# Reading gates and convolution rows back by own tile, and measuring attention rows behind the copies of turned probabilities

## The chip, the cores and the metric

The kernel runs on all 8 cores of one Trainium2 chip, each core with the same program on its own rows. A run's time is the device time, in microseconds, of the slowest core. TensorE (PE in the rows) multiplies, VectorE (DVE) and ScalarE (ACT) do the elementwise work, GpSimd (POOL) a few tiny operations, and SyncE (SP) issues nearly all DMAs, in order, on one queue.

## The reference

A residual block of 2048 tokens and 1024 channels. A convolution branch and a differential-attention branch work on the same normalised input; each is multiplied by a sigmoid gate, the sum goes through one output projection, a norm and the residual add. Cut to what matters here:

```python
y_c = conv_branch(u_c, z_c, ...)                      # convolution branch, (2048, 1024)
p = softmax(sc)                                       # two maps per head
p = p[:, :, 0] - lam * p[:, :, 1]                     # their difference weights the values
o = einsum('bhqs,bshv->bqhv', p, v)
o = rmsnorm(o, sub_g) * (1.0 - lambda_init)           # a norm of each head's rows
y_a = (o * silu(z_a)) @ w_attn_proj
gates = sigmoid(g.reshape(B, S, 2, D_MODEL))
mixed = gates[:, :, 0] * y_c + gates[:, :, 1] * y_a
out = mixed @ w_out
x = x + rmsnorm(out, norm_post_g)
```

## The kernel before

Each core owns two tiles of 128 rows (`OWN = 2`). Up to about 300 us it projects the inputs, runs the convolution branch and computes keys and values of all 2048 tokens; the gates of the attention branch (`gate_spill[2]`, `gate_spill[3]`, one for each half of the 1024 channels) and the gated convolution rows (`conv_spill`) are written to DRAM on the way. Nothing of the change lies in that part.

Then come 8 attention steps `s` (two own tiles, four heads; steps 0, 1, 4, 5 are tile 0 with 1024 keys, the others tile 1 with 2048). The work of a step is spread over the engines by hand-written loops, one for each engine, that wait on semaphores:

- TensorE computes the scores of step s (L1910), turns the probabilities of step s - 2 by transposes against the identity (L1768, jobs `p_t`) and multiplies them with the values (L1930, job `pv`).
- VectorE adds the distance bias and takes the row maximum (L1311), negates it (L1320), later forms the probabilities of step s - 1 from both exponential maps (L1341, `subtract_maps`), scales the finished rows of step s - 3 (L1349, `gate_out`) and takes the low halves of split late weights (L1139).
- ScalarE computes the exponentials (L958, `exps`), copies turned probabilities out of PSUM (L968, `copy_probs`), measures the sum of squares of the finished rows of step s - 3 (L975, `measure_out`), and takes the high halves of the late weights (L996).
- GpSimd turns each measure into 1/rms in three tiny operations: `o_eps` (L1097), `o_var` (L1100), `o_rstd` (L1103). `gate_out` waits for the last.

In steps 4 and 5 (`COPIES_BETWEEN`) the copies stand between the exponentials of the two maps.

The late weights (`w_late`, 12 pieces of 512 KB: 4 of the attention projection, 8 of the output projection, pieces 4 to 11) come by DMA during the steps (L672) and are split into a high part by ScalarE and a low part by VectorE. After the last scores have left PSUM, SP reads the gates back (L686, `gate_back`, it lies where the distances lay) and, when the probabilities of step 6 are turned, the convolution rows (L692, `conv_back`).

The end runs, for each own tile i: attention projection `ya`, two halves; `mix(i, half)` on VectorE (L1372: times the gate; L1375: plus the convolution rows); transposes `m_t` of the mixed rows on TensorE (L1768); their split (`split_mixed`: L985 on ScalarE, L1139 on VectorE); the output projection (L1695); squares, gain, residual. In VectorE's loop `mix(0, 0)` waits for both gates and for `conv_back` of tile 0, and stands behind `gate_out(6)` and the low parts of late pieces 6 and 7. In ScalarE's loop the high parts of late pieces 10 and 11 stand ahead of `split_mixed(0)`.

Of the kernel before, what the change touches and what calls it, by code (L numbers as in the profile page):

```python
# [24 lines left out]
BANK = 512  # L25
# [4 lines left out]
OWN = 2  # L30
# [12 lines left out]
LATE_CHUNKS = 4 + KD  # L43
# [209 lines left out]
def program(nc, ctx, dram):  # L253
# [124 lines left out]
    for s in range(STEPS):  # L378
        n = key_blocks(s) * BANK
# [17 lines left out]
    gate_back = mem.at("gate_back", distance_at, [P, OWN, D_MODEL])  # L397
    conv_back = mem.at("conv_back", r0 + 32 * KB, [P, OWN, D_MODEL])
# [10 lines left out]
    def sem(name):  # L409
        return ctx.enter_context(nc.semaphore(name))  # L410
# [36 lines left out]
    late_hi_ready, late_lo_ready = sem("late_hi_ready"), sem("late_lo_ready")  # L447
    post_g_loaded, gate_back_loaded = sem("post_g_loaded"), sem("gate_back_loaded")
    conv_back_loaded, x_own_loaded = [sem(f"conv_back_loaded{i}") for i in range(OWN)], sem("x_own_loaded")
# [66 lines left out]
    def _(sp):  # L516
# [162 lines left out]

        for n in range(6, LATE_CHUNKS):  # L680
            load_late(n)
        for job in scores_of(STEPS - 1):
            wait_drained(sp, job)
        for n in range(2):
            sp.wait_ge(gate_spilled[2 + n], 16)
            sp.dma_start(gate_back[:, :, n * BANK:(n + 1) * BANK], dram["gate_spill"][2 + n])\  # L686
                .then_inc(gate_back_loaded, 16)

        wait_filled(sp, ("p_t", STEPS - 2, key_blocks(STEPS - 2) - 1))
        sp.wait_ge(conv_spilled, 16)  # L690
        for i in range(OWN):
            sp.dma_start(conv_back[:, i, :], dram["conv_spill"][:, i, :]).then_inc(conv_back_loaded[i], 16)  # L692

# [10 lines left out]
    def _(act):  # L704
# [299 lines left out]
        for s in range(2, STEPS):  # L1004
            exps(s - 1, (0,))
            if s not in COPIES_BETWEEN:
                exps(s - 1, (1,))
            if s >= 3:
                measure_out(s - 3)
            copy_probs(s - 2)  # L1010
            if s in COPIES_BETWEEN:
                exps(s - 1, (1,))
            if s + 2 < STEPS:
                split_query(s + 2)
            for n in LATE_IN_STEP.get(s, ()):
                split_late(n)
# [120 lines left out]
    def _(dve):  # L1137
# [513 lines left out]
        split_late(7)  # L1651
        dve.wait_ge(gate_back_loaded, 32)
        dve.wait_ge(conv_back_loaded[0], 16)
# [7 lines left out]
        gate_out(STEPS - 1)  # L1661
        split_attention(1)
        dve.wait_ge(conv_back_loaded[1], 16)
        mix(1, 0)
# [409 lines left out]
```

## Time and profile before

| | |
|---|---|
| time of 3 runs | 413.55 us median, 413.54 to 413.99 |
| the profiled execution | 414.09 us, span of its slowest core (core 4) 412.3 us |
| spans of the 8 cores | 409.5 to 412.3 us |
| busy, core 4 | PE 394.5 us (96%), DVE 280.3 (68%), ACT 196.4 (48%), POOL 59.6 (14%) |
| granted TensorE clock | 0.996 to 0.998 of full speed |
| chain that ended last | PE 82%, DVE 5%, issue 5%, ACT 4%, DMA 3%, POOL 1% |

All rows below are of core 4, the slowest, where nothing else is said. A timeline row gives start, length, engine, line, operation, output and inputs, and in brackets how long the engine stood idle before it and what ended that. "issue" there means that no instruction of the profile ended the idle time (it can be a DMA's landing). "DMA to landing" runs from the issue on SP to the moment the data are there.

### The profile page before, as it was taken

The page shows a single profiled execution, that of the slowest core. Times are in us where ns is not written, and L with a number is a line of the kernel's source. Part 1 is how long each engine was busy: PE and PEld are TensorE (multiplying, and loading weights), DVE is VectorE, ACT ScalarE, POOL GpSimd, SP SyncE. Part 2 cuts the span into 40 slices and gives each one's busy share as a digit, 9 for nine tenths or more (in the row PEclk, how much of TensorE's full clock was granted, in tenths as well). Part 3 has the DMA queues.
Part 4 walks back from the last instruction along what each step waited for, and adds up shares of the span by engine and source line. Part 5 has one row for each costly group of instructions (what it writes and reads, how often), then busy time and mean ns, then how long its engine had stood idle before and what let it go on. Part 6 is the DMA issues. An engine that isn't in the chain of part 4 may idle for free.

```text
span 412.3 us, 5344 instructions; the slowest of 8 cores (409.5 to 412.3 us)
## 1 busy us (share of the span) xinstructions
PE 394.5 (96%) x2007; PEld 333.2 (81%) x2007; DVE 280.3 (68%) x469; ACT 196.4 (48%) x298; POOL 59.6 (14%) x109
## 2 busy tenths in 40 slices
PE   1999999999999999999999999999999989998994
PEld 1999987888887888888888888888888779797783
DVE  1887977999999729837224162267468989988342
ACT  4857946717664563274044341022044986964120
POOL 0030203602011200300021010200110131322000
PEclk9999999999999999999999999999999999999998
DMA  7999944556798695100484402000110420692011
GB/s 182 309 285 325 349 133 147 209 147 179 273 284 252 243 299 186 53 0 0 105 303 156 172 7 103 6 19 2 51 52 3 163 91 0 205 295 95 21 51 51
DMA packets 18113, 59.85 MB, mean 145 GB/s; under 512 B 1948, under 2 KB 2600, under 8 KB 17960
## 3 DMA queue, kind: packets, MB, share of 16 engines
q1 hardware_dynamic: 17368, 58.21, 43.5%
q10 hardware_dynamic: 720, 1.30, 1.3%
q8 instruction: 16, 0.26, 0.3%
q14 instruction: 9, 0.07, 0.1%
HBM read 55.31 MB, written 4.20 MB: 144 GB/s over the span
## 4 chain that ended last, share of the span: by engine, by line
PE 82%; DVE 5%; issue 5%; ACT 4%; DMA 3%; POOL 1%; SPq 0%; DVEq 0%; POOLq 0%; ACTq 0%
PE banks L1695 54%; PE banks L1798 16%; PE banks L1724 4%; PE banks L1910 3%; PE banks L1768 3%; DVE scores L1311 2%; DMA conv_back<-conv_spill 2%; DMA own_all<-own_first 2%; PE banks L1930 1%; ACT scores L958 1%; DVE probs L1341 1%; DVE late_lo L1139 1%; ACT probs_t L968 1%; ACT late_hi L996 0%; POOL o_rstd L1103 0%
## 5 line engine op out<-in xcount | busy, mean ns | idle before, releaser
L1695 PE MATMUL banks<-kv_hi,x_parts 128*128 128x512 f32 x320 | 99.0, 390 | 0.0
L1695 PEld LDWEIGHTS banks<-kv_hi,x_parts 128*128 128x128 f32 x320 | 59.7, 188 | 12.2
L1695 PE MATMUL banks<-kv_lo,x_parts 128*128 128x512 f32 x160 | 62.3, 389 | 0.0
L1798 PE MATMUL banks<-x_parts,kv_hi 128*128 128x512 f32 x192 | 59.5, 391 | 0.0
L1220 DVE SCALAR_TENSOR_TENSOR conv_out<-conv_in,small,conv_out 128x256 f32<-128x256 f32 x120 | 49.0, 478 | 0.0
L1139 DVE TENSOR_TENSOR w_lo<-w_raw,w_hi 128x1024 fp32r<-128x1024 f32 x36 | 43.2, 1220 | 7.3 <-ACT w_hi L729 7.2
L729 ACT CAST w_hi<-w_raw 128x1024 fp32r<-128x1024 f32 x35 | 36.3, 1049 | 19.7 <-DMA w_raw<-w_early 19.4
L1798 PEld LDWEIGHTS banks<-x_parts,kv_hi 128*128 128x128 f32 x192 | 35.7, 188 | 7.5
L1695 PE MATMUL banks<-w_hi,own_hi 128*128 128x512 f32 x96 | 38.1, 397 | 0.0
L1695 PE MATMUL banks<-w_lo,own_hi 128*128 128x512 f32 x96 | 37.8, 394 | 0.0
L1695 PE MATMUL banks<-w_hi,own_lo 128*128 128x512 f32 x96 | 37.8, 394 | 0.0
L1798 PE MATMUL banks<-x_parts,kv_lo 128*128 128x512 f32 x96 | 37.4, 389 | 0.0
L1139 DVE TENSOR_TENSOR x_parts<-x_raw,x_parts 128x1024 fp32r<-128x1024 f32 x16 | 19.3, 1222 | 23.6 <-ACT x_parts L744 23.6
L1695 PEld LDWEIGHTS banks<-kv_lo,x_parts 128*128 128x128 f32 x160 | 30.0, 188 | 6.3
L802 ACT CAST keys<-k_rows 64x512 fp32r<-64x512 f32 x24 | 14.9, 619 | 36.4 <-DVE k_rows L1282 36.1
L1061 POOL TENSOR_SCALAR mean_sq<-ssq 128x1 f32<-128x1 f32 x16 | 9.7, 607 | 150.4 <-ACT rows_early L749 91.1
L1232 DVE TENSOR_SCALAR values<-banks,value_scale 128x512 f32<-128x512 f32 x16 | 12.0, 749 | 27.0 <-PE banks L1695 17.0
L958 ACT ACTIVATE scores<-scores,neg_max 128x1024 f32<-128x1024 f32 (+1 forms) x16 | 25.2, 1578 | 6.1 <-DVE neg_max L1320 6.1
L744 ACT CAST x_parts<-x_raw 128x1024 fp32r<-128x1024 f32 x16 | 16.8, 1049 | 21.9 <-DMA x_raw<-x_cols 21.9
L1910 PE MATMUL banks<-keys,q_parts 128*128 128x512 f32 x96 | 25.8, 406 | 0.3 <-DVE row_max L1311 0.2
L1291 DVE TENSOR_TENSOR keys<-k_rows,keys 64x512 fp32r<-64x512 f32 x24 | 16.5, 686 | 12.4 <-ACT keys L802 12.1
L1930 PE MATMUL banks<-values,probs_t 128*128 128x128 f32 x192 | 23.1, 275 | 0.0
(180 smaller groups left out, 715.6 us busy)
## 6 DMA issues: line engine op xcount, KB each, us to landing
w_raw<-w_early SPq DMA_DIRECT2D x35, 512.0 KB, 5.8
x_raw<-x_cols SPq DMA_DIRECT2D x16, 512.0 KB, 4.8
late_raw<-w_late SPq DMA_DIRECT2D x12, 512.0 KB, 4.8
kv_raw<-w_early SPq DMA_DIRECT2D x8, 512.0 KB, 15.0
rows_early<-x_rows SPq DMA_DIRECT2D x8, 512.0 KB, 6.1
rows_late<-x_rows SPq DMA_DIRECT2D x8, 512.0 KB, 6.2
b_raw<-w_early SPq DMA_DIRECT2D x4, 512.0 KB, 16.4
gate_spill<-gate_piece SPq DMA_DIRECT2D x4, 512.0 KB, 5.5
```

What stands on the lines that cost most here:

```text
L729: nc.scalar.copy(w_hi[slot][:, :], w_raw[slot][:, :]).then_inc(w_hi_ready, 1)
L744: nc.scalar.copy(x_high(t), x_raw[SLOT[t]][:, :, :]).then_inc(x_hi_ready, 1)
L802: nc.scalar.copy(keys[rows, h, m, group_columns(g)], k_rows[rows, n % 2, :]).then_inc(kt_hi_ready, 1)
L958: nc.scalar.activation(row, row, ACT.Exp, bias=neg_max[:, s % 2, m:m + 1], scale=slope(step_head(s)), accum_out=row_sum[:, s, m:m + 1]).th ...
L1139: nc.vector.tensor_tensor(out, raw, high.bitcast(F32), ALU.subtract).then_inc(signal, 1)
L1220: nc.vector.scalar_tensor_tensor(out=dst, in0=src, scalar=taps[:, c, tap:tap + 1], in1=dst, op0=ALU.mult, op1=ALU.add).then_inc(conv_step, 1)
L1291: done = nc.vector.tensor_tensor(keys[low, h, m, group_columns(g)], k_rows[high, n % 2, :], keys[high, h, m, group_columns(g)].bitcast(F32 ...
L1695: done = nc.tensor.matmul(out, a, w, start=first and part == 0, stop=last and part == 2)
L1724: done = nc.tensor.matmul(outs[c], wl if part == 2 else wh, own_lo[:, k, :] if part == 1 else own_hi[:, k, :], start=k == 0 and part == 0, ...
L1798: done = nc.tensor.matmul(out.rearrange("p (a b n) -> p a b n", a=2, b=2), w[:, k, cols], x, start=k == 0 and part == 0, stop=k == KD - 1 ...
L1910: done = nc.tensor.matmul(out[:, half * BANK:(half + 1) * BANK], q_parts[:, s % 2, m, part, :], keys[:, step_head(s), m, block * BANK:(blo ...
L1930: done = nc.tensor.matmul(out[:, 0:P], probs_t[s][:, k, :], values[:, k, step_head(s) * P:(step_head(s) + 1) * P], start=k == 0, stop=k == ...
```

## The change

Two edits. On SP, the gates are no longer read back by channel halves for both tiles but by own tile, in four DMAs of 256 KB in place of two of 512 KB; the gates and the convolution rows of tile 0 are issued ahead of late pieces 10 and 11, those of tile 1 behind them. `mix(0, ...)` waits for the gates of tile 0 alone. On ScalarE, in steps 3 to 7, `measure_out(s - 3)` stands behind `copy_probs(s - 2)` and no longer ahead of it.

```diff
-    post_g_loaded, gate_back_loaded = sem("post_g_loaded"), sem("gate_back_loaded")
+    post_g_loaded, gate_back_loaded = sem("post_g_loaded"), [sem(f"gate_back_loaded{i}") for i in range(OWN)]
...
-        for n in range(6, LATE_CHUNKS):
+        def load_back(i):
+            for n in range(2):
+                sp.dma_start(gate_back[:, i, n * BANK:(n + 1) * BANK], dram["gate_spill"][2 + n, :, i, :])\
+                    .then_inc(gate_back_loaded[i], 16)
+            sp.dma_start(conv_back[:, i, :], dram["conv_spill"][:, i, :]).then_inc(conv_back_loaded[i], 16)
+
+        for n in range(6, LATE_CHUNKS - 2):
             load_late(n)
         for job in scores_of(STEPS - 1):
             wait_drained(sp, job)
         for n in range(2):
             sp.wait_ge(gate_spilled[2 + n], 16)
-            sp.dma_start(gate_back[:, :, n * BANK:(n + 1) * BANK], dram["gate_spill"][2 + n])\
-                .then_inc(gate_back_loaded, 16)
-
         wait_filled(sp, ("p_t", STEPS - 2, key_blocks(STEPS - 2) - 1))
         sp.wait_ge(conv_spilled, 16)
-        for i in range(OWN):
-            sp.dma_start(conv_back[:, i, :], dram["conv_spill"][:, i, :]).then_inc(conv_back_loaded[i], 16)
+        load_back(0)
+        for n in range(LATE_CHUNKS - 2, LATE_CHUNKS):
+            load_late(n)
+        load_back(1)
...
             if s not in COPIES_BETWEEN:
                 exps(s - 1, (1,))
+            copy_probs(s - 2)
             if s >= 3:
                 measure_out(s - 3)
-            copy_probs(s - 2)
             if s in COPIES_BETWEEN:
                 exps(s - 1, (1,))
...
-        dve.wait_ge(gate_back_loaded, 32)
+        dve.wait_ge(gate_back_loaded[0], 32)
         dve.wait_ge(conv_back_loaded[0], 16)
         mix(0, 0)
...
         split_attention(1)
+        dve.wait_ge(gate_back_loaded[1], 32)
         dve.wait_ge(conv_back_loaded[1], 16)
         mix(1, 0)
```

SP's queue near the end, before (the number behind `late_raw` is the piece):

```order
L672 DMA late_raw9_202<-w_late 128x1024
L672 DMA late_raw10_203<-w_late 128x1024
L672 DMA late_raw11_204<-w_late 128x1024
L686 DMA gate_back_209<-gate_spill 128x2x512 x2
L692 DMA conv_back_210<-conv_spill 128x1024 x2
L695 DMA x_own_211<-own_rows 128x2x1024
```

And the same place now:

```order
L672 DMA late_raw9_202<-w_late 128x1024
L682 DMA gate_back_209<-gate_spill 128x512 x2
L684 DMA conv_back_210<-conv_spill 128x1024
L672 DMA late_raw10_203<-w_late 128x1024
L672 DMA late_raw11_204<-w_late 128x1024
L682 DMA gate_back_209<-gate_spill 128x512 x2
L684 DMA conv_back_210<-conv_spill 128x1024
L700 DMA x_own_211<-own_rows 128x2x1024
```

Late pieces 10 and 11 went from ahead of all read-backs to behind those of tile 0.

ScalarE in step 5, before (`probs_t3` are the turned probabilities of step 3; the ACTIVATE that writes `o_ssq` is the measure of step 2's rows):

```order
L996 CAST late_hi4_173<-late_raw4_197 128x1024
L958 ACTIVATE scores_152,row_sum_69<-scores_152,neg_max_68 128x1024
L975 ACTIVATE banks,o_ssq_71<-banks 128x128
L968 COPY probs_t3_160<-banks 128x512 x4
L958 ACTIVATE scores_152,row_sum_69<-scores_152,neg_max_68 128x1024
L951 CAST q_parts_92<-banks 128x2x128
```

And now:

```order
L1001 CAST late_hi4_173<-late_raw4_197 128x1024
L963 ACTIVATE scores_152,row_sum_69<-scores_152,neg_max_68 128x1024
L973 COPY probs_t3_160<-banks 128x512 x4
L980 ACTIVATE banks,o_ssq_71<-banks 128x128
L963 ACTIVATE scores_152,row_sum_69<-scores_152,neg_max_68 128x1024
L956 CAST q_parts_92<-banks 128x2x128
```

The measure passed four copies and now stands right ahead of the second map's exponential; steps 3, 4, 6 and 7 move in the same way.

## Rows read from the trace of the kernel before

**Rows 1.** Spans of the cores (core, span, mean granted TensorE clock):

```profile
core 4: 412.3 us, clock 0.996
core 7: 411.5 us, clock 0.998
```

**Rows 2.** Chain of waits, core 4 (start us, length us, what):

```profile
362.46 6.77 DMA conv_back<-conv_spill
```

**Rows 3.** Timeline, VectorE, core 4 (start, length, [idle before <- what ended it]):

```profile
372.41 0.69 DVE L1372 TENSOR_TENSOR mixed<-banks,gate_back 128x512 f32<-128x512 f32 x1 [0.92 <-issue]
```

**Rows 4.** Timeline, TensorE, core 4, the waits of the end:

```profile
373.88 0.66 PE L1768 MATMUL banks<-ident,mixed 128*128 128x128 f32 x4 [0.74 <-DVE mixed L1375]
375.21 0.65 PE L1768 MATMUL banks<-ident,mixed 128*128 128x128 f32 x4 [0.67 <-DVE mixed L1375]
...
377.41 0.47 PE L1695 MATMUL banks<-late_hi,mixed_hi 128*128 128x512 f32 x1
```

**Rows 5.** Timeline, VectorE, cores 1 and 7, the same first mix:

```profile
369.77 0.69 DVE L1372 TENSOR_TENSOR mixed<-banks,gate_back 128x512 f32<-128x512 f32 x1 [0.36 <-issue]
371.87 0.69 DVE L1372 TENSOR_TENSOR mixed<-banks,gate_back 128x512 f32<-128x512 f32 x1
```

**Rows 6.** Timeline of SP's queue, core 4 (both gate issues merged):

```profile
361.17 1.19 SPq L686 DMA_DIRECT2D gate_back<-gate_spill  x2
```

**Rows 7.** Tiles conv_back, then late_raw, core 4, from 285 us on:

```profile
DMA to landing us min/median/max: 9.9/10.1/10.3
DMA to landing us min/median/max: 3.2/4.8/7.7
```

**Rows 8.** Windows, core 4 (busy by engine, clock, DMA share, GB/s last):

```profile
358.00:372.00 14.00, 13.61 (x98) 12.31 (x97) 12.10 (x18) 10.46 (x18) 3.51 (x7) 1.00 0.96 295
```

**Rows 9.** Timeline, ScalarE, core 4, the end:

```profile
372.05 2.02 ACT L996 CAST late_hi<-late_raw 128x1024 fp32r<-128x1024 f32 x2
374.58 0.58 ACT L985 CAST mixed_hi<-banks 128x512 fp32r<-128x512 f32 x1 [0.50 <-PE banks L1768]
```

**Rows 10.** Timeline, ScalarE, core 4, steps 4 and 5:

```profile
329.52 0.26 ACT L975 ACTIVATE banks<-banks 128x128 f32<-128x128 f32 x1
...
329.80 1.05 ACT L968 COPY probs_t<-banks 128x512 f32<-128x512 f32 x2
...
336.49 0.27 ACT L975 ACTIVATE banks<-banks 128x128 f32<-128x128 f32 x1
...
340.33 1.16 ACT L958 ACTIVATE scores<-scores,neg_max 128x1024 f32<-128x1024 f32 x1
```

**Rows 11.** Timeline, GpSimd, core 4:

```profile
336.97 1.26 POOL L1097 TENSOR_SCALAR o_eps<-row_sum,lam 128x1 f32<-128x1 f32 x1 [5.62 <-ACT banks L975]
...
338.69 0.55 POOL L1103 TENSOR_TENSOR o_rstd<-o_var,minus_half 128x1 f32<-128x1 f32 x1
...
355.17 0.34 POOL L1097 TENSOR_SCALAR o_eps<-row_sum,lam 128x1 f32<-128x1 f32 x1 [8.39 <-ACT banks L975]
...
356.83 1.40 POOL L1103 TENSOR_TENSOR o_rstd<-o_var,minus_half 128x1 f32<-128x1 f32 x1
```

**Rows 12.** Timeline, VectorE, core 4, steps 5 to 7:

```profile
340.35 1.22 DVE L1139 TENSOR_TENSOR late_lo<-late_raw,late_hi 128x1024 fp32r<-128x1024 f32 x1
...
342.01 0.34 DVE L1349 SCALAR_TENSOR_TENSOR attn_gate<-banks,o_rstd,attn_gate 128x128 f32<-128x128 f32 x1
...
345.17 1.23 DVE L1311 CUSTOM_DVE_ANT_0 scores<-banks,distance 128x1024 f32<-128x1024 f32 x1 [0.16 <-PE banks L1910]
...
347.89 1.28 DVE L1311 CUSTOM_DVE_ANT_0 scores<-banks,distance,row_max 128x1024 f32<-128x1024 f32 x1 [0.35 <-PE banks L1910]
...
355.33 2.49 DVE L1341 SCALAR_TENSOR_TENSOR probs<-scores,coef 128x1024 f32<-128x1024 f32 x2
358.26 0.35 DVE L1349 SCALAR_TENSOR_TENSOR attn_gate<-banks,o_rstd,attn_gate 128x128 f32<-128x128 f32 x1 [0.44 <-POOL o_rstd L1103]
...
362.38 0.69 DVE L1355 CAST attn_hi<-banks 128x512 fp32r<-128x512 f32 x1 [1.03 <-PE banks L1768]
```

## The prediction, made before the changed kernel ran

> **What bounds the kernel now.** I read the spans of the cores first. Core 4 ends last at 412.3 us, core 7 0.8 us earlier [rows 1]; the profiled execution took 414.09 us, so some 1.8 us lie outside the span, and it is 0.54 us above the median of the runs, 413.55. Half a us is thus what this kernel varies by on its own, and the change must be weighed against that: 0.2%, what a measurement of it can tell from no change, is 0.83 us.
>
> The chain of waits comes next. Near the end it leaves the engines for one piece: a DMA that reads the convolution rows back, issued at 362.46 [rows 2]. The timeline of VectorE shows what it holds up. The first mix of tile 0 starts at 372.41 after 0.92 us of idle time that no instruction ended [rows 3]. The landing time of that DMA, 9.9 to 10.3 us after issue [rows 7], gives 362.46 + 9.9 = 372.36, which is that start. VectorE was free at 371.49.
>
> TensorE waits for the mix twice: 0.74 us before the first transposes of the mixed rows, 0.67 us before the second, and begins the output projection at 377.41 [rows 4]. From there on its timeline shows hardly a gap to the end, so what the first mix gains, the end gains, as long as nothing else is late.
>
> Is it so on every core? No. On core 1 the idle time before the same mix is 0.36 us, and core 7, the second slowest, shows none: VectorE's own work ends last there [rows 5]. The metric is the slowest core, so core 7 caps the gain.
>
> **The read-backs.** SP issues the first gate when the last scores have left PSUM, at 361.17, and needs 1.19 us for two issues [rows 6]. Up to there the queue carries late pieces 8 to 11. In the 14 us from 358 to 372 the DMA engines are 96% busy and move 295 GB/s [rows 8]: that is 4.1 MB, the eight transfers of 512 KB (four late pieces, two gates, two halves of the convolution rows), and the convolution rows of tile 0 come last but one. So the landing at 372.4 is a matter of bytes queued ahead, not of a late issue.
>
> After the change, 0.5 MiB of gates and 0.5 MiB of convolution rows go into a queue that holds no late piece 10 or 11. A late piece of 512 KB lands at the earliest 3.2 us after issue [rows 7]; its bytes take 0.52 MB / 295 GB/s = 1.8 us, so 1.4 us are fixed. The 1.05 MB ahead of tile 0's mix take 3.6 + 1.4 = 5.0 us, plus one gate issue of 0.6 us: they land near 361.2 + 5.6 = 366.8. If they took the full 10.3 us of the slowest row they would land at 371.5, just when VectorE is free. Either way the 0.92 us go. What is late next is VectorE itself, whose work reaches back without a gap.
>
> The two added issues cost SP about 1.2 us, and the four DMAs carry the same bytes. Nobody waits for SP there: own rows of x follow, which are read at the very end.
>
> What is moved back are late pieces 10 and 11, issued behind three others of about 0.6 us each, near 363.0 and 363.5. Four half-MiB transfers stand before the end of piece 11: 2.1 MB / 295 GB/s + 1.4 = 8.5 us from 361.2, so about 370; by the worst landing, 363.5 + 10.3, it is 373.8. ScalarE takes their high parts at 372.05, in 2.02 us [rows 9], ahead of the split of the mixed rows (0.58 us for the first half). By the first number nothing waits. By the second ScalarE starts piece 11 at 373.8, ends at 374.8, splits to 375.4, and VectorE's low half takes about as long again: 376.0. TensorE then wants the split rows at 377.41 - 0.9 = 376.5 [rows 4]. So even the worst row leaves 0.5 us; from a landing at 374.3 on there is loss. Tile 1's gates and rows, another MiB, land near 373 and are read only after the output projection of tile 0.
>
> Value of this part on core 4: -0.92 us. On core 1 -0.36, on core 7 0.
>
> **The measures.** In step 4 the measure at 329.52 is followed at once by two copies of 1.05 us [rows 10]. These copies start 0.28 us earlier, the measure fills the same place behind the four copies, and the second exponential starts as before. TensorE's transposes come 0.28 us earlier and then wait that much longer for the next probabilities, which hang on that exponential. Value 0. In steps 3 and 6 the measure's reader, the gate on VectorE, stands behind two or more score operations that end later than the delayed measure is through GpSimd: value 0; without that cover the 1.05 us of two copies would be the price.
>
> In step 5 the measure at 336.49 ran inside a wait for TensorE. Behind the copies it stands directly in front of the second exponential, now at 340.33 [rows 10], and pushes it by 0.28 us. Worse is its reader. GpSimd begins 0.48 us after a measure begins (336.97 against 336.49) [rows 10, 11], so it begins at 340.81, while VectorE takes the low part of a late piece, 340.35 to 341.57 [rows 12]. How GpSimd fares beside such work two rows show: `o_rstd` takes 0.55 us at 338.69 but 1.40 us at 356.83, where it ends at 358.23, 0.4 us behind a pair of VectorE operations that read two on-chip tiles (355.33 to 357.82) [rows 11, 12].
>
> The Trainium skill says this too, in "SBUF — State Buffer", section "Who interferes with whom": a VectorE instruction with two SBUF inputs and a GpSimd instruction that reads SBUF share a read port, and the one that issues second is blocked until the first is done. The trace agrees, with 1.40 us against 0.55; by that rule this edit costs time, without it the edit would be free.
>
> Held so, `o_eps` ends near 341.9. From the end of `o_eps` to the end of `o_rstd` pass 339.24 - 338.23 = 1.0 us [rows 11]; the gate of step 2's rows starts near 342.9 and not at 342.01. VectorE is 0.8 to 0.9 us later. It had 0.16 us of idle time before the first score of step 6 and 0.35 us before the third [rows 12]; 0.3 to 0.4 us remain and go on to the exponentials of step 6, for which ScalarE, VectorE and TensorE all wait. Not held, GpSimd is through at 342.2, the gate starts 0.28 us late with the exponential, and the idle times swallow it: 0. I take the held case, +0.3.
>
> In step 7 the gate of step 4's rows waits for GpSimd already, 0.44 us [rows 12]. The measure comes two copies later, 1.05 us, so `o_eps` starts at 356.2 instead of 355.17, in the middle of the pair. One of the three operations can slip in between the two, as happened before; then `o_rstd` ends near 358.7 and VectorE is 0.4 us later, or 0.9 us if GpSimd is held through both. Queued behind that gate are two score operations, the gate of step 5 and the last exponentials. VectorE idles 1.03 us at 362.38 for the transposes of tile 0's rows [rows 12], and these stand behind other TensorE work, so 0.4 is hidden; of 0.9 some 0.3 would not be, since those transposes need the gate of step 5. I take 0, with 0.3 as the upper bound.
>
> Bounds of this part: 0 to +0.6, value +0.3. A gain I exclude: no wait of TensorE at the end hangs on the copies alone.
>
> **The sum.** Against the profiled execution: core 4 -0.92 + 0.3 = 411.7, core 7 +0.3 = 411.8, so the slowest goes from 412.3 to 411.8 and the execution from 414.09 to 413.6. At the median run the slowest core's wait isn't known; between 0 and 0.92 I take core 1's 0.36. Then 413.55 - 0.36 + 0.3 = 413.5. That is my forecast: no difference that can be told.
>
> **The rivals.**
>
> *The landing wait is the slowest core's in every run, and the measures are free.* For it: the slowest core is just the one with the longest wait. Against it: core 7, 0.8 us behind with no wait. It gives 413.55 - 0.92 = 412.6, faster.
>
> *Late piece 11 becomes what ScalarE waits for.* Place: its high part, ahead of the split of tile 0's mixed rows. It decides from a landing at 374.3 on, and each us beyond costs one us. For it: the 10.3 us of the slowest landing lead to within 0.5 us of it, and all cores now ask for the same bytes in one burst. Against it: the queue ahead of piece 11 is 1.5 MiB, less than before the convolution rows. One us beyond, and no gain left from a core like 7, gives 413.55 + 0.3 + 1.0 = 414.8 at worst, 414.2 if half of it is met.
>
> *GpSimd is held longer in both steps.* +0.6 and only 0.36 back: 413.8, the same by the bound.
>
> *The change doesn't move TensorE:* if the slowest core of a run is one like core 7, where VectorE's own work and not the landing ends last [rows 5], only the +0.3 is seen: 413.85.
>
> **How the numbers follow.** Forecast 0.50, with a range of its own of 413.0 to 413.9. First rival 0.20, late piece 0.10, GpSimd 0.10, no move 0.10. Faster than 412.72: the first rival, less a little, 0.18. Slower than 414.38: most of the late piece and some of the two others, 0.13. Within: 0.69. The range goes from 412.6, the first rival, to 414.3, short of the late piece at its worst.
>
> **What would show it.** In the changed profile the first mix should have no idle time of the kind "issue" on any core, and the landing of tile 0's convolution rows lie under 7 us from issue. TensorE's first wait for the mix should vanish and the second stay near 0.6. `o_eps` of step 5 should take over 0.9 us and the gate behind it start 0.8 us later against the exponential. Wrong would be: ScalarE idle until late pieces 10 or 11 land; step 5's `o_eps` at 0.34 us; or a gap of TensorE before the output projection.

## The result, and the profile after

The changed kernel takes 415.11 us (median of 7 runs, 414.67 to 416.16) against 413.59 us of the kernel before on the same chip (median of 7): a ratio of 1.0038, with a 95% interval of 1.0026 to 1.0050. That is 1.5 us slower, or 1.1 to 2.1 by the interval, where the prediction had 413.5 and a range up to 414.3. The profiled execution took 415.09 us. One of the seven executions before was a slow one (461.08 us), which the ratio leaves out.

The spans come first, as in [rows 1]. The slowest of the cores after:

```profile
core 5: 413.3 us, clock 0.996
```

The granted clock is 0.996 as before, so the loss is not one of TensorE's speed. Busy time of the engines, of the page's first part (before: PE 394.5, DVE 280.3, ACT 196.4, POOL 59.6):

```profile
PE 395.6 (96%) x2007; PEld 333.7 (81%) x2007; DVE 280.4 (68%) x469; ACT 196.3 (48%) x298; POOL 66.3 (16%) x109
```

Three engines do what they did; GpSimd alone is busier, by 6.7 us, with the same number of operations. As a total that misleads: most of it lies in the first 200 us, which the change doesn't touch, and the kernel with the read-backs alone (below) has 65.4 us and no loss. Only the windows of the last stretch, before (core 4) and after (core 5), bear on the change, with 1.2 us more on GpSimd (columns as in [rows 8]; GpSimd is the fifth engine):

```profile
300.00:415.00 115.00, 103.19 (x604) 86.64 (x602) 81.51 (x139) 59.24 (x103) 18.67 (x34) 0.98 0.27 90
```

```profile
300.00:415.00 115.00, 104.62 (x608) 87.45 (x606) 82.36 (x139) 59.47 (x103) 19.84 (x34) 0.98 0.28 92
```

How long an engine is busy thus doesn't tell; where it is busy, and who waits, does.

The spans on their own can't say where 1.5 us went, since the cores of one execution start their attention steps 2.53 us (before) and 3.25 us (after) apart. Of the 1.0 us between the slowest spans before and after, 0.88 is such a later start. So I count from a fixed point: the start of the first `attn_gate` operation on VectorE, step 0's rows (326.91 us on core 4 before, 327.79 on core 5 after). Start of later operations from there, in us:

| | gate, rows of step 2 | step 3 | step 4 | step 6 | first mix of tile 0 |
|---|---|---|---|---|---|
| before, all cores | 15.10 | 23.85 | 31.35 | 41.97 | 44.49 on three cores that do not wait for the landing, 44.8 to 44.9 on four, 45.50 on core 4 |
| after, all cores | 15.94 | 24.36 | 32.50 | 43.29 | 45.83 |
| difference | +0.84 | +0.51 | +1.15 | +1.32 | +1.34 to +0.33 |

On each kernel the cores agree within 0.06 us up to the gate of step 6. The loss thus arises in the attention steps, in three jumps: +0.84, of which 0.33 are given back; +0.64 at the gate of step 4; +0.17 more at that of step 6. The output projection begins at 50.8 to 50.9 after, and at 49.5 to 50.5 before.

The marks do not give the whole 1.5 us. At the mix, at the start of the projection and at the last residual operation the mean of the eight cores is 1.0 us later, since five cores waited for the landing before and had part of the delay already. That lies just under the measured interval. The rest would have to come from how late the slowest core of a run starts, which varies by itself.

The jumps in the rows. VectorE after, core 5, which answer to [rows 12] and [rows 3]:

```profile
341.26 1.22 DVE L1144 TENSOR_TENSOR late_lo<-late_raw,late_hi 128x1024 fp32r<-128x1024 f32 x1
...
343.73 0.35 DVE L1354 SCALAR_TENSOR_TENSOR attn_gate<-banks,o_rstd,attn_gate 128x128 f32<-128x128 f32 x1 [0.46 <-POOL o_rstd L1108]
...
349.28 1.28 DVE L1316 CUSTOM_DVE_ANT_0 scores<-banks,distance,row_max 128x1024 f32<-128x1024 f32 x1 [0.25 <-PE banks L1916]
...
356.72 2.49 DVE L1346 SCALAR_TENSOR_TENSOR probs<-scores,coef 128x1024 f32<-128x1024 f32 x2
360.29 0.35 DVE L1354 SCALAR_TENSOR_TENSOR attn_gate<-banks,o_rstd,attn_gate 128x128 f32<-128x128 f32 x1 [1.08 <-POOL o_rstd L1108]
...
364.05 0.69 DVE L1360 CAST attn_hi<-banks 128x512 fp32r<-128x512 f32 x1 [0.67 <-PE banks L1774]
...
368.15 2.49 DVE L1346 SCALAR_TENSOR_TENSOR probs<-scores,coef 128x1024 f32<-128x1024 f32 x2
371.08 0.35 DVE L1354 SCALAR_TENSOR_TENSOR attn_gate<-banks,o_rstd,attn_gate 128x128 f32<-128x128 f32 x1 [0.45 <-POOL o_rstd L1108]
...
373.62 0.69 DVE L1377 TENSOR_TENSOR mixed<-banks,gate_back 128x512 f32<-128x512 f32 x1
```

The gates of steps 2, 4 and 6 wait for GpSimd: 0.46, 1.08 and 0.45 us, where before only that of step 4 waited, 0.44 us. The mix at the end waits for nothing. What GpSimd does in these three places, core 5 after, against [rows 11]:

```profile
341.74 0.96 POOL L1102 TENSOR_SCALAR o_eps<-row_sum,lam 128x1 f32<-128x1 f32 x1 [6.14 <-ACT banks L980]
...
357.52 1.74 POOL L1102 TENSOR_SCALAR o_eps<-row_sum,lam 128x1 f32<-128x1 f32 x1 [7.34 <-ACT banks L980]
...
367.88 0.34 POOL L1102 TENSOR_SCALAR o_eps<-row_sum,lam 128x1 f32<-128x1 f32 x1 [6.30 <-ACT banks L980]
368.32 1.24 POOL L1105 TENSOR_SCALAR o_var<-o_ssq,o_eps 128x1 f32<-128x1 f32 x1
369.65 1.40 POOL L1108 TENSOR_TENSOR o_rstd<-o_var,minus_half 128x1 f32<-128x1 f32 x1
```

And the last of them, the chain for the rows of step 6, in the kernel before (core 4):

```profile
365.85 0.42 POOL L1097 TENSOR_SCALAR o_eps<-row_sum,lam 128x1 f32<-128x1 f32 x1 [6.21 <-ACT banks L975]
366.38 0.26 POOL L1100 TENSOR_SCALAR o_var<-o_ssq,o_eps 128x1 f32<-128x1 f32 x1
366.73 1.45 POOL L1103 TENSOR_TENSOR o_rstd<-o_var,minus_half 128x1 f32<-128x1 f32 x1
```

In these rows each operation that starts beside a VectorE operation with two on-chip inputs is held till about that one's end, or longer: `o_eps` at 341.74 till 342.70, with `late_lo` ending at 342.48; `o_eps` at 357.52 till 359.26, through *both* operations of the pair, which ends at 359.21. Before, two of the three operations for step 6's rows were through by 366.64, about when the pair started (366.48), and only `o_rstd` was held, by the first of the pair alone (till 368.18); the gate at 368.88 found it done. After, `o_var` is caught by the first and `o_rstd` by the second, till 371.05, and the gate waits.

TensorE's waits for the mix, core 5 after, against [rows 4]:

```profile
375.09 0.66 PE L1774 MATMUL banks<-ident,mixed 128*128 128x128 f32 x4 [0.27 <-DVE mixed L1380]
376.41 0.66 PE L1774 MATMUL banks<-ident,mixed 128*128 128x128 f32 x4 [0.67 <-DVE mixed L1380]
```

The first fell from 0.74 to 0.27 against core 4, the second stayed. On the other cores the first wait is new or longer: all eight have 0.27 to 0.29 after, while six of the cores before show none and core 1 had 0.18. The read-backs themselves: landing of tile 0's convolution rows after their issue at 364.1, then of late pieces 10 and 11, and the DMA traffic while they wait and while they move (windows as in [rows 8]):

```profile
DMA to landing us min/median/max: 8.6/8.6/8.6
DMA to landing us min/median/max: 9.4/9.7/10.1
363.00:365.50 2.50, 2.43 (x22) 2.24 (x21) 1.79 (x7) 2.09 (x3) 0.00 (x0) 1.00 0.08 13
366.00:372.00 6.00, 6.00 (x33) 5.02 (x32) 5.48 (x8) 3.86 (x7) 2.98 (x3) 1.00 0.87 196
```

### The profile page after: what moved, and what is told of

Read it like the earlier page. It is cut to its first block, busy times and chain, and to the rows that moved or that the text cites. A ratio compares the mean times of both kernels' runs of the same rounds, so it can differ in the third digit from the quotient of the medians.

```text
span 413.3 us, 5347 instructions; the slowest of 8 cores (410.0 to 413.3 us)
## 1 busy us (share of the span) xinstructions
PE 395.6 (96%) x2007; PEld 333.7 (81%) x2007; DVE 280.4 (68%) x469; ACT 196.3 (48%) x298; POOL 66.3 (16%) x109
## 4 chain that ended last, share of the span: by engine, by line
PE 77%; DVE 6%; DMA 5%; ACT 5%; issue 4%; POOL 1%; SPq 0%; DVEq 0%; POOLq 0%; ACTq 0%
PE banks L1701 51%; PE banks L1804 16%; PE banks L1730 4%; PE banks L1916 3%; PE banks L1774 2%; DMA conv_back<-conv_spill 2%; DVE scores L1316 2%; DMA w_raw<-w_early 2%; ACT scores L963 2%; DMA own_all<-own_first 2%; ACT probs_t L973 1%; DVE w_lo L1144 1%; DVE probs L1346 1%; DVE conv_out L1225 1%; POOL o_eps L1102 1%
## 5 line engine op out<-in xcount | busy, mean ns | idle before, releaser
L1144 DVE TENSOR_TENSOR w_lo<-w_raw,w_hi 128x1024 fp32r<-128x1024 f32 x36 | 43.3, 1222 | 8.4 <-ACT w_hi L734 8.3
L1066 POOL TENSOR_SCALAR mean_sq<-ssq 128x1 f32<-128x1 f32 x16 | 13.2, 823 | 146.9 <-ACT rows_early L754 88.3
```

The costliest lines, as they stand in the source:

```text
L1144: nc.vector.tensor_tensor(out, raw, high.bitcast(F32), ALU.subtract).then_inc(signal, 1)
```

## The experiments

Each kernel computes the full reference. Times are ratios to the kernel before on the same chip; a ratio carries 0.15 to 0.25% either way, some 0.6 to 1.0 us. Where less than that matters I use the marks of the table above, which repeat to 0.1 us on the eight cores of an execution as long as no core waits for a landing.

There is a third measure, the mean span of the eight cores, over the same runs as the ratio. The time goes by the slowest core, which in one kernel's runs lies 1.4 us above that mean and in another's 2.9, by who starts late; the mean evens this out. Its differences to the kernel before, each with two standard errors, stand beside the ratios below. For the changed kernel it is 411.75 us; in the experiments' runs of the kernel before it lies between 410.66 and 410.85, so that its difference is about +1.0.

**1. Which of the two edits costs the time.** The read-backs alone (the changed kernel with the measure back in its old place):

```diff
-            copy_probs(s - 2)
             if s >= 3:
                 measure_out(s - 3)
+            copy_probs(s - 2)
```

> The read-backs in the new order, the measures where they stood. GpSimd theory (the loss comes from measures that reach GpSimd later, in steps 5 and 7): from the gate of step 0's rows to that of step 6's rows 41.97 us as before, to the first mix 44.5 us on every core with no idle time ahead of it, time 0 to 0.6 us below the kernel before (ratio 0.9985 to 1.000). Late-weight theory (late pieces 10 and 11 come later and hold ScalarE ahead of the split of the mixed rows): time 0.5 to 1.5 us above, ratio 1.001 to 1.004, as in the full change, with ScalarE or TensorE idle between the first mix and the output projection.

The measures alone (the kernel before, with the same two lines the other way round):

> The measures behind the copies, the read-backs as before. GpSimd theory: gates of steps 2, 4 and 6 wait for GpSimd as in the full change, 43.3 us from the gate of step 0's rows to that of step 6's; the first mix then comes 45.8 us after the first gate, and the landing, which follows the issue near the end of step 7 by 10 us, comes later too by what the last scores are late (1.15 us), so it may hold the mix again; time 1.2 to 2.0 us above the kernel before, ratio 1.003 to 1.005. Late-weight theory: no difference from the kernel before, ratio 0.999 to 1.001.

The read-backs alone give 0.9998 (0.9982 to 1.0015), the measures alone 1.0039 (1.0023 to 1.0055), as much as the whole change; the mean spans are -0.15 ± 0.26 and +1.12 ± 0.18 us. The marks say the same: with the read-backs alone the gates stand where they stood before, and the first mix is at 44.5 on every core, right behind VectorE's own work; with the measures alone all are as in the changed kernel (15.95, 24.38, 32.5, 43.3, mix 45.85). VectorE there, core 2:

```profile
343.69 0.35 DVE L1349 SCALAR_TENSOR_TENSOR attn_gate<-banks,o_rstd,attn_gate 128x128 f32<-128x128 f32 x1 [0.46 <-POOL o_rstd L1103]
...
360.25 0.35 DVE L1349 SCALAR_TENSOR_TENSOR attn_gate<-banks,o_rstd,attn_gate 128x128 f32<-128x128 f32 x1 [1.09 <-POOL o_rstd L1103]
...
371.05 0.35 DVE L1349 SCALAR_TENSOR_TENSOR attn_gate<-banks,o_rstd,attn_gate 128x128 f32<-128x128 f32 x1 [0.44 <-POOL o_rstd L1103]
...
373.59 0.68 DVE L1372 TENSOR_TENSOR mixed<-banks,gate_back 128x512 f32<-128x512 f32 x1
```

The three waits are there with the old read-backs, and with them the landing wait has gone too: VectorE is so late that the old read-backs land in time. So in the changed kernel the new read-backs have nothing left to do on VectorE, and late pieces 10 and 11 are not what costs there.

With the read-backs alone they do cost something, on two of the eight cores. ScalarE and TensorE, core 1:

```profile
373.41 1.05 ACT L1001 CAST late_hi<-late_raw 128x1024 fp32r<-128x1024 f32 x1 [1.24 <-DMA late_raw<-w_late]
376.98 0.47 PE L1701 MATMUL banks<-late_hi,mixed_hi 128*128 128x512 f32 x1 [0.34 <-issue]
```

The mix is at 44.5 as on the others, but ScalarE stands 1.24 us before the late pieces, which are ahead of the split of the mixed rows in its queue, and the projection begins at 50.06 instead of 49.5. On core 3 it is 49.69, with 1.13 us on ScalarE. The late-weight theory is thus true of these two cores, at 0.2 and 0.6 us, and not of the change's loss.

**2. Which steps.** The new read-backs throughout, and the measure behind the copies in some steps only; for steps 3, 4 and 6 (the other two kernels have 5 and 7 in its place):

```diff
+            if s >= 3 and s not in (3, 4, 6):
+                measure_out(s - 3)
             copy_probs(s - 2)
-            if s >= 3:
+            if s in (3, 4, 6):
                 measure_out(s - 3)
```

> The read-backs in the new order, and the measures behind the copies in steps 3, 4 and 6 only. GpSimd theory: the marks of the read-backs alone, 15.1 us to the gate of step 2's rows, 23.9 to step 3's, 44.5 to the first mix, all from the first gate and within 0.1 us; time that of the read-backs alone, ratio to the kernel before 0.999 to 1.001. If the later copies or measures cost something of their own in every step, some 0.2 us a step: 45.1 us, ratio 1.001 to 1.002.

> The read-backs in the new order, and the measure behind the copies in step 5 alone. GpSimd theory: the gate of step 2's rows 0.8 us late against the first gate, 0.5 us of it left at the gate of step 3's rows and carried to the first mix (45.0 us after the first gate); in step 7 no wait beyond 0.44 us; time 0.5 us above the run with the read-backs alone, ratio to the kernel before 1.000 to 1.0015. Late-weight theory: as the full change, 1.003 to 1.004.

> The read-backs in the new order, and the measure behind the copies in step 7 alone. GpSimd theory: nothing up to the gate of step 3's rows (23.85 us after the first gate); then the gate of step 4's rows waits 1.1 us for GpSimd instead of 0.44, the gate of step 6's rows again some 0.45, and the first mix comes 0.8 us late (45.3 us after the first gate); time 0.8 us above the run with the read-backs alone, ratio to the kernel before 1.0005 to 1.0025. If the wait of step 7 is hidden as predicted, the first mix comes at 44.5 us and the ratio is that of the read-backs alone. Late-weight theory: as the full change, 1.003 to 1.004.

| measure moved in | ratio (95%) | mean span, us | gates of steps 2, 3, 4, 6 | first mix |
|---|---|---|---|---|
| none | 0.9998 (0.9982 to 1.0015) | -0.15 ± 0.26 | 15.1, 23.85, 31.35, 41.96 | 44.5 |
| 3, 4, 6 | 0.9990 (0.9974 to 1.0006) | -0.20 ± 0.21 | 15.14, 23.89, 31.39, 42.01 | 44.54; 44.76 on core 6 |
| 5 | 1.0007 (0.9989 to 1.0026) | +0.16 ± 0.24 | 15.89, 24.3, 31.8, 42.42 | 44.95; 45.28 on core 7 |
| 7 | 1.0052 (1.0029 to 1.0076) | +0.83 ± 0.53 | 15.1, 23.85, 32.0, 42.8 | 45.33 |
| all | 1.0038 (1.0026 to 1.0050) | about +1.0 | 15.94, 24.36, 32.50, 43.29 | 45.83 |

The two cores named apart waited for the landing even with the new read-backs. By the marks of the others, step 5 costs 0.45 us at the mix, step 7 0.83, the other three 0.04; together 1.32 of the 1.33. The costs add up, so the mechanism is one in each step and not between them. The times alone would not show this: step 7 alone is above its expected ratio (at most 1.0025) and above the whole change. It rests on four executions, in which the slowest core was 2.9 us above the mean of the eight, against 1.5 in the kernel before; the mean span is up by 0.83 us, the price at the mix. Step 7 comes in two parts, as its rows show. VectorE and GpSimd, core 7, the measure moved in step 7 alone:

```profile
360.97 0.35 DVE L1356 SCALAR_TENSOR_TENSOR attn_gate<-banks,o_rstd,attn_gate 128x128 f32<-128x128 f32 x1 [1.08 <-POOL o_rstd L1110]
...
364.74 0.69 DVE L1362 CAST attn_hi<-banks 128x512 fp32r<-128x512 f32 x1 [0.67 <-PE banks L1776]
...
371.77 0.35 DVE L1356 SCALAR_TENSOR_TENSOR attn_gate<-banks,o_rstd,attn_gate 128x128 f32<-128x128 f32 x1 [0.45 <-POOL o_rstd L1110]
```

```profile
358.19 1.75 POOL L1104 TENSOR_SCALAR o_eps<-row_sum,lam 128x1 f32<-128x1 f32 x1 [9.34 <-ACT banks L980]
...
369.01 1.25 POOL L1107 TENSOR_SCALAR o_var<-o_ssq,o_eps 128x1 f32<-128x1 f32 x1
370.34 1.40 POOL L1110 TENSOR_TENSOR o_rstd<-o_var,minus_half 128x1 f32<-128x1 f32 x1
```

The gate of step 4 waits 1.08 instead of 0.44 us: +0.64. VectorE's idle time before `attn_hi` shrinks from 1.03 to 0.67, which hides 0.36, so its own work is 0.28 late from there. But ScalarE's last exponentials hang on the row maxima that VectorE computes *ahead* of that idle time, so they and the measure behind them are the full 0.64 late. Relative to the pair of probabilities that catches GpSimd, the chain of step 6's rows is 0.36 later than before, and that pushes its second operation into the pair: the gate, which before started 0.08 us ahead of the pair's modelled end, now starts 0.44 us behind it. That is 0.52 more; 0.28 + 0.52 = 0.80, against 0.83 at the marks.

**3. Is it GpSimd held by VectorE?** Two kernels change what runs beside what, with the measure where the change put it. In the first, `o_eps`, which doesn't need the measure, waits for the exponentials' sums only and so runs ahead of it; two operations are left behind the measure:

```diff
-            pool.wait_ge(o_ssq_ready, s + 1)
+            pool.wait_ge(exp_ready, MAPS * (s + 1))
             nc.gpsimd.tensor_scalar(o_eps[:, s:s + 1], ...)
+            pool.wait_ge(o_ssq_ready, s + 1)
```

> The full change, with GpSimd's first operation, o_eps, which does not need the measure, run ahead of the wait for it (it waits for the exponentials of its step), so that two operations instead of three lie between a measure and its gate. GpSimd theory: the gate of step 2's rows some 0.35 us earlier than in the full change (15.6 us from the first gate), that of step 4's rows 0.35 to 0.7 us earlier, and the first mix at 45.0 to 45.5 us instead of 45.83; time 0.3 to 0.8 us below the full change, ratio to the kernel before 1.0015 to 1.003. If the loss is not in that chain: 45.83 us and ratio 1.0038.

In the second, VectorE's low part of the late piece in step 5 goes between the two score operations, so that `o_eps` meets a score operation (one input from PSUM) instead:

```diff
+                if s == 5 and piece == pieces(s)[-1]:
+                    split_late(LATE_BY_STEP[s])
                 add_distance(s, *piece)
-            if s in LATE_BY_STEP:
+            if s in LATE_BY_STEP and s != 5:
                 split_late(LATE_BY_STEP[s])
```

> The full change, with one VectorE operation moved: the low part of late piece 2 stands between the two score operations of step 5 instead of behind them, so that VectorE works on a score (one input from PSUM) and not on a difference of two on-chip tiles when GpSimd starts on the measure. Port theory: o_eps of step 5 takes 0.34 us instead of 0.96, the gate of step 2's rows comes 15.4 us after the first gate instead of 15.94, that of step 3's at 23.9 instead of 24.36, the first mix at 45.3 to 45.4 instead of 45.83; ratio to the kernel before 1.002 to 1.003. If GpSimd's operation is slow for another reason (a measure that comes late, a slow start of its own), o_eps still takes 0.9 us or more and the marks are those of the full change.

The second kernel's GpSimd, core 4:

```profile
341.13 0.34 POOL L1102 TENSOR_SCALAR o_eps<-row_sum,lam 128x1 f32<-128x1 f32 x1 [6.16 <-ACT banks L980]
...
356.46 1.75 POOL L1102 TENSOR_SCALAR o_eps<-row_sum,lam 128x1 f32<-128x1 f32 x1 [6.85 <-ACT banks L980]
```

Beside a score operation the same `o_eps` takes 0.34 us and not 0.96, and the gate of step 2 doesn't wait (15.42 instead of 15.94); in step 7, which this kernel leaves alone, it is held 1.75 us as before the edit. The first mix comes at 45.38: the 0.45 of step 5 are back, the 0.83 of step 7 are not. The time is 1.0026 (1.0006 to 1.0047), the mean span +0.83 ± 0.26 us. The Trainium skill's rule that was weighed in the prediction ("SBUF — State Buffer", section "Who interferes with whom": a VectorE instruction that reads two SBUF operands blocks a GpSimd instruction reading SBUF till it is done) says which partner matters, and these two rows agree with it: 0.34 us beside the score operation, 1.75 beside the pair.

The first kernel's GpSimd, core 0:

```profile
341.00 0.88 POOL L1106 TENSOR_SCALAR o_var<-o_ssq,o_eps 128x1 f32<-128x1 f32 x1 [6.25 <-ACT banks L980]
...
356.35 0.62 POOL L1106 TENSOR_SCALAR o_var<-o_ssq,o_eps 128x1 f32<-128x1 f32 x1 [7.02 <-ACT banks L980]
357.06 1.40 POOL L1109 TENSOR_TENSOR o_rstd<-o_var,minus_half 128x1 f32<-128x1 f32 x1
...
366.08 0.33 POOL L1106 TENSOR_SCALAR o_var<-o_ssq,o_eps 128x1 f32<-128x1 f32 x1 [5.89 <-ACT banks L980]
366.50 0.55 POOL L1109 TENSOR_TENSOR o_rstd<-o_var,minus_half 128x1 f32<-128x1 f32 x1
```

In step 7 `o_var` is held for the rest of the pair's first operation, `o_rstd` for its second, and the gate of step 4 waits 0.44 us as in [rows 12]; the chain of step 6's rows has its last operation under way 0.2 us before the pair starts (366.70), is through at 367.05, and its gate waits for nothing. In step 5 `o_var` is still held, 0.88 us, but one operation fewer follows: the gate is at 15.50 and no longer waits. The first mix is at 44.55 to 44.67 on seven cores, earlier than the 45.0 to 45.5 that I had expected, because I had not counted on the chain of step 6's rows getting ahead of the pair again. So the moved measure with one GpSimd operation less behind it costs about 0.1 of the 1.33 us. The time is 1.0008 (0.9994 to 1.0022), the mean span -0.01 ± 0.17 us. In the profiled execution the eighth core, core 0, waits 1.00 us for the landing even with the new read-backs, and it is among the two slowest.

**4. What the read-backs are worth.** They pay more where VectorE asks earlier. So the low part of a late piece (`split_late(7)`) goes behind both mixes of tile 0, which calls the mix 1.1 us earlier; once on the read-backs alone, once on the kernel before:

```diff
         split_late(6)
-        split_late(7)
...
         mix(0, 1)
+        split_late(7)
```

> The read-backs in the new order alone, with the low part of late piece 7 on VectorE behind the two mixes of tile 0 instead of ahead of them. What held the first mix on most cores of the kernel before was VectorE's own work. Theory: the first mix 43.4 us after the first gate instead of 44.5 on every core, no idle time ahead of it, both of TensorE's waits for the mix (0.27 to 0.74 and 0.62 to 0.67 us) gone, the end 0.6 to 0.9 us earlier on every core; ratio to the kernel before 0.997 to 0.9985. Rival: the split of late pieces 7 and 8, now behind the mixes, becomes what TensorE waits for at the output projection, and the ratio is 0.999 to 1.001.

> The kernel before, both read-backs and measures as they stood, with the low part of late piece 7 behind the two mixes of tile 0. It asks what the read-back order is worth once VectorE is ready 1.14 us sooner. Theory (the old order lands tile 0's convolution rows 44.5 to 45.5 us after the first gate): VectorE is ready at 43.4 and waits for the landing on every core, 0.5 to 2 us, the first mix comes at 44 to 45.4, and the time is that of the kernel before, ratio 0.999 to 1.001. Rival (the landings were early and VectorE alone was late): first mix at 43.4 on nearly all cores, ratio 0.998 to 0.9985.

With the new read-backs the mix comes at 43.35 to 43.46 on six cores, 1.1 us earlier; on cores 3 and 7 it waits 0.44 and 0.60 us for the landing. With the old ones all eight cores wait for the landing, 0.74 to 1.73 us. So the new order does bring the rows earlier: they land 41.0 to 44.0 us from the first gate, with the old order 44.1 to 45.1, and in the kernel before 43.6 to 45.5. But the times are 1.0000 (0.9985 to 1.0014), where I had expected 0.9985 or less, and 1.0013 (0.9994 to 1.0032). ScalarE and TensorE of the first, core 7, show where the 1.1 us stop on the slow cores:

```profile
373.76 2.12 ACT L1001 CAST late_hi<-late_raw 128x1024 fp32r<-128x1024 f32 x2 [1.89 <-DMA late_raw<-w_late]
375.78 1.06 ACT L990 CAST mixed_hi<-banks 128x512 fp32r<-128x512 f32 x2
```

```profile
377.19 0.47 PE L1701 MATMUL banks<-late_hi,mixed_hi 128*128 128x512 f32 x1 [1.29 <-issue]
```

ScalarE waits 1.89 us for late pieces 10 and 11, stands with that before the split of the mixed rows, and the output projection starts after a hole of 1.29 us; cores 3 and 5 have holes of 1.30 and 1.15. The prediction's second rival is thus real in a kernel whose attention steps are not late. On the other five cores the projection begins at 49.05 to 49.26, 0.2 to 0.4 us earlier than on the unwaiting cores of the kernel before (49.5): TensorE had only 0.62 us of waiting for the mix there, and a hole of 0.19 to 0.38 us is left, whose end the profile puts down to no instruction.

The last pair takes the long hole away as well: `split_mixed(0)` ahead of late pieces 10 and 11 on ScalarE, `o_eps` early, the mix early. Once with the new read-backs, once with the old; the measure in its old place in both.

```diff
         copy_probs(STEPS - 1)
+        split_mixed(0)
         for n in LATE_IN_STEP[STEPS + 1]:
             split_late(n)
-        split_mixed(0)
```

> A version made from what the runs showed: the read-backs in the new order; the measures where they stood; o_eps ahead of the wait for the measure; the low part of late piece 7 behind the mixes of tile 0; on ScalarE the split of tile 0's mixed rows ahead of the high parts of late pieces 10 and 11, so that a late landing of these no longer holds it. Theory: first mix 43.4 us after the first gate (up to 44 where the landing is late), no idle time of TensorE before the output projection, where the run with the low part moved alone still had 1.29 us on its slowest core; the end 0.7 to 1.2 us earlier, ratio to the kernel before 0.997 to 0.9985. Rival: late pieces 10 and 11, split later, are waited for in the output projection itself, ratio 0.999 to 1.001.

> The same version with the read-backs in the old order. Theory: the first mix waits for the landing on most cores (44 to 45.4 us after the first gate), late pieces 10 and 11 are early; ratio to the kernel before 0.998 to 1.0, 0.05 to 0.2% above the same version with the new order. Rival: the old order is as good or better, since it lets no late piece come late; ratio equal to or below the one with the new order.

With the new read-backs six cores have the mix at 43.35 and the last residual operation 0.45 us earlier than the unwaiting cores of the kernel before (79.8 against 80.27 from the first gate); cores 5 and 6 wait 0.59 and 0.76 us for the landing and lose it again. The time is 1.0003 (0.9987 to 1.0018). With the old ones every core waits, 0.27 to 2.15 us, and it is 1.0013 (0.9996 to 1.0029). VectorE with the new read-backs, core 6, the slowest:

```profile
371.61 0.69 DVE L1378 TENSOR_TENSOR mixed<-banks,gate_back 128x512 f32<-128x512 f32 x1 [0.76 <-issue]
```

By its time no version that I ran is measurably faster than the kernel before. The mean spans tell more. With the mix early the new read-backs give -0.49 ± 0.21 us and the old ones +0.52 ± 0.27; in the last pair it is -0.74 ± 0.22 and +0.65 ± 0.22. So the new order is worth 1.0 to 1.4 us to the average core there, and the time hides it: it goes by the slowest core, which with the new order was, in both profiled executions, the one that waited longest for the landing.

## Why the prediction was wrong

**The step that failed** is the term for the measures in step 7: "I take 0, with 0.3 as the upper bound". It measured 0.83. Two things went wrong in it, and the second is the larger.

- *How long GpSimd is held.* I had both cases, a slip between the two operations (+0.4) and held through both (+0.9), and all of the first and most of the second hidden by VectorE's idle 1.03 us. It was held through both, at a price of +0.64 at the gate, and the idle time hid 0.36 of it, not 0.6: the transposes that end that idle time came later too, as I had granted for the worse case. That leaves 0.28, within my upper bound.
- *Who else hangs on the late gate.* I listed the score operations, the gate of step 5 and the last exponentials behind it, and followed VectorE's queue to its next idle time. I did not follow ScalarE's: exponentials, measure of step 6's rows, GpSimd, gate of step 6. That chain has no idle time at `attn_hi` to lose the delay in, and it ended 0.7 us before the gate needed it. It began 0.36 us later against VectorE and ended 1.2 us later, because it fell one operation further into the next pair. This is the rest, some 0.5.

**Step 5** had the right mechanism and a price too small: +0.3 said, 0.45 measured. `o_eps` took 0.96 us ("over 0.9"), and the gate came 0.84 later ("0.8 to 0.9"), of which I let 0.51 drain in idle time before scores of step 6; 0.33 to 0.34 drained. Of the two idle times that I spent (0.16 and 0.35 in [rows 12]) the first is gone, but 0.25 us stay before the third score operation, ended by TensorE's scores as before: those came later too.

**Steps 3, 4 and 6** were taken as zero: 0.04, right.

**The read-backs.** The mix no longer waits in the changed kernel, as said. TensorE's first wait was to vanish; it is 0.27 us on every core, because VectorE is late. The worth of the read-backs, −0.36 at the median run, doesn't show by itself: 0.9998, with an interval that would still hold it, and late pieces 10 and 11 eat part of it on single cores. In the changed kernel they do nothing at all, because VectorE, 1.33 us late, would have met the old landing as well (the measures alone have no landing wait). The sum itself does not suffer from that: on a core that waited 0.36 us the delay fills the wait first, whatever the order of the read-backs. With 1.33 in place of 0.3 it gives 413.55 − 0.36 + 1.33 = 414.5, and 414.9 on a core that did not wait, against 415.11 measured.

The landing was also mis-sized. "Under 7 us from issue" was 8.6 on core 5 and 6.9 to 8.8 over the cores, against 8.0 to 9.9 before: 1.1 us less on the mean, where the prediction had the rows landing 5.6 us earlier (366.8 against 372.4). Its sum took 295 GB/s and counted the bytes issued ahead alone. On core 5 next to nothing moved up to 365.5 (13 GB/s), then 196 GB/s from 366 to 372. By this rate I estimate that 1.2 MB had moved at 372, more than the 1.05 MB of tile 0, which still had not landed; so transfers issued behind it must have taken a share. The landing is worst where it matters: 6.9 to 7.4 us on the four cores that issue it by 362.3 us of their own span, 8.5 to 8.8 on the four that are later (cores 1, 2, 5 and 6), which are the four with the longest spans. Late pieces 10 and 11 took 9.4 and 10.1 us, near the worst row that I had used, and ScalarE waited for them on four cores, 0.16 to 0.81 us in all (0.18 on core 5). ScalarE idle at that place was one of my signs of being wrong; here it cost nothing, since TensorE shows no hole before the projection on any core.

**The rivals.** The first, 412.6, needed the measures to be free, and they were not; the second, the late pieces, is real on single cores of other versions and not here. "GpSimd is held longer in both steps" had the right engine, both steps and the right sign, and a price of less than half (+0.6, with 0.36 back, 413.8). The last, 413.85, had the read-backs worth nothing, as they were in the changed kernel, but the measures at +0.3. My bounds for this part, 0 to +0.6, came from a single engine's queue and were too narrow by the cross-engine chain; they should have held one more held operation, about 1.2 us, for the gate whose GpSimd chain ended 0.7 us before its need.

## What to carry to other kernels

When a step is delayed, follow every engine that takes something from it to its next wait, not the one engine whose idle time you are counting: idle time hides the delay only for what stands behind it. A small operation of GpSimd beside VectorE work with two on-chip inputs did not slide smoothly here, it jumped by a whole VectorE operation of 1.2 us, so before moving what feeds it, look at how many operations of its chain still finish before the next such VectorE operation, and at how much time its reader has left. An earlier landing is worth nothing when the same change makes its reader later. And where the cores start apart, look at the mean span of the cores beside the slowest one: it shows a gain or a loss of 0.5 us that the time of the slowest hides.

## What the runs showed of the hardware

- A GpSimd operation that starts during the first of two back-to-back VectorE operations with two on-chip inputs can be held through both: 1.74 us for one that takes 0.34 alone. Others get their turn between the two (`o_var`, 1.24 us, then `o_rstd`). It goes by the operation and not by the moment of its start: over all cores of the 13 profiled executions, from 300 us on, `o_eps`, started 0.33 to 0.81 us into a pair of probabilities, was held through both in 56 of 56 cases; `o_var`, started 0.16 to 0.80 us in, and `o_rstd`, 0.18 to 0.25 us in, got through behind the first in 88 of 88 and 64 of 64. Why, the runs don't show. On the gates of steps 2, 4 and 6 all eight cores of an execution had the same waits within 0.02 us.
- Putting a transfer at the head of the queue did not make it land quickly. With late pieces 10 and 11 issued behind them, tile 0's convolution rows still took 8.6 us. Up to 365.5, 2.2 us behind the issue of the first gate, the DMA engines were nearly still (13 GB/s); from 366 to 372 they were busy 87% and moved 196 GB/s, less than the 96% and 295 GB/s of [rows 8]. That eight cores ask for some 3.1 MB each at about the same time is one possible cause; it is only argued, and no run separates it.
- Issues on SP grew long in this burst: the first two gates took 0.80 us together, the two late pieces behind them 2.28 and the last two gates 2.83.

SP's queue after, core 5:

```profile
363.25 0.80 SPq L682 DMA_DIRECT2D gate_back<-gate_spill  x2
364.09 0.43 SPq L684 DMA_DIRECT2D conv_back<-conv_spill  x1
364.56 2.28 SPq L672 DMA_DIRECT2D late_raw<-w_late  x2
366.88 2.83 SPq L682 DMA_DIRECT2D gate_back<-gate_spill  x2
```
